# Query and key projections of a float32 encoder layer by seven half-depth products in place of eight

### What does this kernel compute?

```python
def mixer_block(h, w_in, ...):                     # h: 512 + 64 normed tokens x 1024
    proj = h @ w_in
    aq, ak, av, bq, bk, bv, bglr, bog, cz, cxbc, cdt = jnp.split(proj, offsets, axis=-1)
    q, k, v = heads(aq, H_A), heads(ak, H_A), heads(av, H_A)      # 8 heads of 64
    att = band_attention(q, k, v, rel_bias(rel_table, rel), valid)
    # B: gated linear attention from bq, bk, bv;  C: state-space scan from cxbc, cdt
    mixed = jnp.concatenate([att, gla_out, ssm_out], axis=-1)
    return mixed @ w_out, ...                      # then residual, router, 16 experts, norm
```

### Which lines change?

For each block of 128 channels the four results (queries and keys, each for the first and the second half of the tokens) are made from seven products of four depth blocks; before they took eight of that size, as four products of eight depth blocks. The four weight combinations of a block are computed on GpSimd, two blocks in SBUF at a time, and the four token combinations on VectorE once. Products 6, 7 and 4 are summed in PSUM onto the bank that begins with product 1, and product 3 onto product 5; product 2 has its own start. ScalarE moves the bank after products 1, 5, 6 and 4. After 3, 7 and 2 VectorE adds the bank to what lies in SBUF, at set places of its program. Because of the buffers of the sums, the load of the cached keys now stands behind those of the output weights, the load of the relative bias behind the last product, and the output weights load after the last products that read the query and key weights.

```diff
+        QK_ORDER = (1, 5, 6, 3, 7, 2, 4)
+        QK_BEGINS = (1, 5, 2)
+        QK_ADDED = {3: 6, 7: 5, 2: 1}
...
-                for g, nm in ((G_Q, "q"), (G_K, "k")):
-                    landed(g)
-                    w = ring(g, WA)
-                    for n in range(8):
-                        j, half = n // 2, HALVES[n % 2]
-                        o = fill((nm, n), turn_bank())
-                        for k in range(KD):
-                            last = mm(o[:, 0:HALF], w[:, k, j * P:(j + 1) * P], hT[:, k, half], start=(k == 0), stop=(k == KD - 1))
-                            if k == KD - 1:
-                                done(last, (nm, n))
-                                result((nm, n))
+                landed(G_Q)
+                landed(G_K)
+                pe.wait_ge(S("token_sums"), 4)
+                for j in range(WA // P):
+                    at = slice(j * P, (j + 1) * P)
+                    wq, wk, ws = ring(G_Q, WA)[:, :, at], ring(G_K, WA)[:, :, at], wsum[:, j % 2]
+                    factors = {1: (wq[:, NEAR], hT[:, NEAR, HALVES[0]]), 5: (ws[:, 0], xs12[:, 0]), 6: (ws[:, 1], xs12[:, 1]),
+                               3: (ws[:, 2], hT[:, FAR, HALVES[1]]), 7: (ws[:, 3], xs3[:, :, :]),
+                               2: (wq[:, FAR], hT[:, FAR, HALVES[0]]), 4: (wk[:, FAR], xs4[:, :, :])}
+                    for n in QK_ORDER:
+                        o = fill(("qk", j, n), turn_bank())
+                        w, x = factors[n]
+                        if n in (5, 6, 3, 7):
+                            pe.wait_ge(S("weight_sums"), 4 * j + (5, 6, 3, 7).index(n) + 1)
+                        for k in range(KD // 2):
+                            last = mm(o[:, 0:HALF], w[:, k], x[:, k], start=(k == 0 and n in QK_BEGINS), stop=(k == KD // 2 - 1),
+                                      skip_group_check=n not in QK_BEGINS)
+                            if k == KD // 2 - 1:
+                                done(last, ("qk", j, n))
+                                result(("qk", j, n))
                             if k % 2:
                                 yield
                         turn += 1
...
-            filled(sp, ("xT", NT - 1, 1))
-            load(stage[:, :, 0:WA], cache_k[0, 0].rearrange("(c p) h d -> p c (h d)", p=P), "cached_k_in")
...
+            load(stage[:, :, 0:WA], cache_k[0, 0].rearrange("(c p) h d -> p c (h d)", p=P), "cached_k_in")
...
-            filled(pool, ("cst", 1))
-            pool.wait_ge(S("conv_out"), 4)
-            src = bass.AP(tensor=relpos_d.tensor, offset=0, ap=[[1, P], [384, HA], [1, 2 * P]])
-            g.dma_start(bias[:, :, :], src).then_inc(S("bias_in"), 16)
+            def weight_sum(j, n):
+
+                at = slice(j * P, (j + 1) * P)
+                wq, wk, ws = ring(G_Q, WA)[:, :, at], ring(G_K, WA)[:, :, at], wsum[:, j % 2]
+                if j == 0 and n == 0:
+                    filled(pool, ("cst", 1))
+                    pool.wait_ge(S("conv_out"), 4)
+                    pool.wait_ge(S(f"w{G_Q % NSLOT}_in"), w_done(G_Q))
+                    pool.wait_ge(S(f"w{G_K % NSLOT}_in"), w_done(G_K))
+                if j >= 2:
+                    filled(pool, ("qk", j - 2, (5, 6, 3, 7)[n]))
+                if n in (1, 2):
+                    pool.wait_ge(S("weight_sums"), 4 * j + n)
+                a, b, op = ((wk[:, NEAR], wk[:, FAR], ALU.add), (ws[:, 0], wq[:, NEAR], ALU.subtract),
+                            (wq[:, FAR], ws[:, 1], ALU.subtract), (wq[:, NEAR], wk[:, NEAR], ALU.subtract))[n]
+                g.tensor_tensor(ws[:, n], a, b, op).then_inc(S("weight_sums"), 1)
...
                 scaled(xD, A_D).then_inc(S("x_skip"), 1)
+                if i < WA // P:
+                    weight_sum(i, 0)
                 pool.wait_ge(S("ssd_w"), i + 1)
                 scaled(xw, A_W).then_inc(S("x_w"), 1)
                 if i + 1 < NT:
                     decay_q(i + 1, 0)
                     decay_q(i + 1, 1)
+                if i < WA // P:
+                    for n in (1, 2, 3):
+                        weight_sum(i, n)
                 inv_rms(A_YS, A_YR, 2, r, "ssd_mean", i + 1, "ssd_rms")
                 inv_rms(A_GS, A_GR, HB, r, "gla_mean", i + 1, "gla_rms")
+            filled(pool, ("qk", WA // P - 1, 4))
+            src = bass.AP(tensor=relpos_d.tensor, offset=0, ap=[[1, P], [384, HA], [1, 2 * P]])
+            g.dma_start(bias[:, :, :], src).then_inc(S("bias_in"), 16)
...
+            token_sum(xs12[:, 0], hT[:, NEAR, HALVES[1]], hT[:, NEAR, HALVES[0]])
+            token_sum(xs3[:, :, :], hT[:, FAR, HALVES[1]], hT[:, NEAR, HALVES[1]])
+            dve.wait_ge(S("token_sums"), 1)
+            token_sum(xs12[:, 1], hT[:, FAR, HALVES[1]], xs12[:, 0])
...
+            token_sum(xs4[:, :, :], hT[:, FAR, HALVES[0]], xs12[:, 1])
...
+            def add_product(key):
+
+                _, j, n = key
+                drained(dve, ("qk", j, QK_ADDED[n]))
+                o = full(dve, key)
+                dst, half, sc = {3: (qT, 1, DH ** -0.5), 7: (kT, 1, 1.0), 2: (qT, 0, DH ** -0.5)}[n]
+                x = dst[:, j, HALVES[half]]
+                free(v.scalar_tensor_tensor(out=x, in0=o[:, 0:HALF], scalar=sc, in1=x, op0=ALU.mult, op1=ALU.add), key)
+
+            def full_mix(key):
+
+                while added_up[0] < len(adds) and adds[added_up[0]][1] <= began[key]:
+                    add_product(adds[added_up[0]][0])
+                    added_up[0] += 1
+                return full(dve, key)
...
+            filled(dve, ("qk", WA // P - 1, 4))
             dve.wait_ge(S("bias_in"), 16)
```

More of the change, by code:

```diff
@@ L112, in encoder_layer @@
         mixT, mixT_at, e = sb("mixT", [P, KD, TOK])
-        cso, _, e = sb("conv_state_out", [4, 2, CH], at=mixT_at)
-        sto, _, e = sb("ssd_state_out", [PC, 2, 2 * P], at=e)
+        xs12, _, e = sb("token_sums_1_2", [P, 2, KD // 2, TOK // 2], at=mixT_at)
         assert e <= mixT_at + 4 * WA // P * TOK
@@ L120, in encoder_layer @@
         assert e <= mixT_at + 4 * KD * TOK
-        stage, stage_at, _ = sb("stage", [P, 2, D])
+        stage, stage_at, stage_end = sb("stage", [P, 2, D])
+        xs3, _, e = sb("token_sum_3", [P, KD // 2, TOK // 2], at=stage_at)
+        sto, _, e2 = sb("ssd_state_out", [PC, 2, 2 * P], at=stage_at + 4 * (D + WA))
+        assert e <= stage_at + 4 * (D + WA) and e2 <= stage_end
         mixer_at = place[0]
@@ L150, in encoder_layer @@
         assert e <= down_end
+        wsum, _, e = sb("weight_sums", [P, 2, 4, KD // 2, P], at=down_at)
+        assert e <= down_end
         h2T, h2T_at, e = sb("h2T", [P, 2, KD, P], at=down_at + 4 * (FE // P) * D)
@@ L174, in encoder_layer @@
         xrel, _, e = sb("bias_table_long", [HA, 384], at=qT_at + 1056)
-        xlast, _, e = sb("x_last_tile", [P, D], at=e)
+        xlast, xlast_at, e = sb("x_last_tile", [P, D], at=e)
+        assert e <= kT_at
+        cso, _, e = sb("conv_state_out", [4, 2, CH], at=xlast_at)
         assert e <= kT_at
@@ L237, in encoder_layer @@
         rt, rt_at, rt_end = sb("router", [P, 16 * NT * NE])
-        slot_i, _, _ = sb("slot_iota_i", [P, P], I32, at=rt_at)
+        slot_i, _, e = sb("slot_iota_i", [P, P], I32, at=rt_at)
+        xs4, _, e = sb("token_sum_4", [P, KD // 2, TOK // 2], at=e)
+        assert e <= rt_end
         assert base + place[0] <= nc.sbuf_usable_end
@@ L394, in encoder_layer @@
         HALVES = [slice(0, HALF), slice(HALF, TOK)]
+        NEAR, FAR = slice(0, KD // 2), slice(KD // 2, KD)
+        QK_ORDER = (1, 5, 6, 3, 7, 2, 4)
+        QK_BEGINS = (1, 5, 2)
+        QK_ADDED = {3: 6, 7: 5, 2: 1}
         NA = NT * HA
@@ L453, in free, with keys_and_queries_placed @@
             ins.then_inc(S(f"bank{fills[key][0]}_free"), 1)
+        def keys_and_queries_placed(eng):
+            drained(eng, ("qk", WA // P - 1, 2))
+            drained(eng, ("qk", WA // P - 1, 4))
         def values_done(eng, p):
@@ L627, in attention_projections @@
                     turn += 1
-                drained(pe, ("k", 6))
-                drained(pe, ("k", 7))
+                keys_and_queries_placed(pe)
                 for i in range(NT):
@@ L806, in _ @@
             meanwhile_until(("v", 1))
-            while len(behind) < sum(key[0] in ("ogz", "q", "k", "v", "kn") for key in fills):
+            while len(behind) < sum(key[0] in ("ogz", "qk", "v", "kn") for key in fills):
                 meanwhile(1)
-            drained(pe, ("k", 6))
-            drained(pe, ("k", 7))
+            keys_and_queries_placed(pe)
             spare[0] = (2, 3)
@@ L941, in _ @@
                     spare[0] = (2, 2)
-            assert wo_k[NT - 2] == 2 * KD and all(key in dict(behind) for key in fills if key[0] in ("ogz", "q", "k", "v", "kn"))
+            assert wo_k[NT - 2] == 2 * KD and all(key in dict(behind) for key in fills if key[0] in ("ogz", "qk", "v", "kn"))
             def places(part, lo, hi):
@@ L1169, in _ @@
             load(rb[:, NG:NG + NE], bc(re_b, NE), "router_in")
```

(74 more changed lines are left out.)

### Where does the old version spend its time?

The page is one execution under the profiler, slowest core; times in us unless marked ns, Lnnn a source line. Parts: engine busy times, 40 slices in busy tenths (PEclk is TensorE's granted clock), DMA queues, the critical chain, the costliest instruction groups (busy, mean ns, idle before and its releaser), DMA issues.

```text
span 565.4 us, 8744 instructions
## 1 busy us (share of the span) xinstructions
PE 534.0 (94%) x3220; PEld 296.8 (52%) x3220; DVE 268.3 (47%) x813; ACT 163.5 (29%) x441; POOL 99.6 (18%) x133
## 2 busy tenths in 40 slices
PE   3999999999999999999999999996999999999982
PEld 2877774556888876444555556554333333333320
DVE  1242455777777654434456564364452232312127
ACT  5412254333333221233444343212111121111213
POOL 4000002434232321100000000101122222221113
PEclk9999999999999999999999999995899999999997
DMA  8933006004003100580654020656499999998464
GB/s 301 367 86 120 30 2 223 0 2 150 0 2 109 41 2 2 189 323 20 225 183 170 1 113 37 190 239 223 113 415 380 395 374 374 373 376 325 101 192 171
DMA packets 38319, 98.10 MB, mean 173 GB/s; under 512 B 8703, under 2 KB 10930, under 8 KB 38246
## 3 DMA queue, kind: packets, MB, share of 16 engines
q1 hardware_dynamic: 30392, 78.25, 37.8%
q0 software_dynamic: 3984, 11.48, 7.7%
q10 hardware_dynamic: 3902, 7.82, 3.9%
HBM read 84.99 MB, written 16.55 MB: 180 GB/s over the span
## 4 chain that ended last, share of the span: by engine, by line
PE 93%; DVE 2%; issue 1%; ACT 1%; DMA 1%; SPq 0%; POOL 0%; DVEq 0%; POOLq 0%; ACTq 0%
PE bank L1006 16%; PE bank L606 11%; PE bank L898 10%; PE bank L499 8%; PE bank L1029 8%; PE bank L621 5%; PE bank L592 5%; PE bank L514 3%; PE bank L695 3%; PE bank L843 2%; PE bank L862 2%; PE bank L988 2%; PE bank L826 2%; PE bank L505 1%; PE bank L882 1%
## 5 line engine op out<-in xcount | busy, mean ns | idle before, releaser
L1006 PE MATMUL bank<-gate_up,expert_xT 128*32 128x512 f32 x384 | 74.8, 623 | 0.0
L606 PE MATMUL bank<-hT,weight_ring 128*128 128x288 f32 x256 | 70.5, 412 | 0.0
L1006 PE MATMUL bank<-weight_ring,expert_xT 128*32 128x512 f32 x384 | 67.8, 603 | 0.7 <-issue 0.7
L898 PE MATMUL bank<-weight_ring,mixT 128*128 128x512 f32 x128 | 60.0, 602 | 0.0
L606 PEld LDWEIGHTS bank<-hT,weight_ring 128*128 128x128 f32 x256 | 46.9, 190 | 12.0 <-issue 1.5
L1303 POOL TENSOR_TENSOR small<-small 128x1 f32<-128x1 f32 (+5 forms) x25 | 19.9, 798 | 174.4 <-DVE small L1869 174.3
L499 PE MATMUL bank<-hT,weight_ring 128*128 128x288 f32 x192 | 47.3, 407 | 0.6 <-ACT gla_v L1487 0.6
L1029 PE MATMUL bank<-down,expert_hiddenT 128*32 128x512 f32 x312 | 43.8, 595 | 0.9 <-ACT expert_hiddenT L1790 0.9
L499 PEld LDWEIGHTS bank<-hT,weight_ring 128*128 128x128 f32 x192 | 36.2, 190 | 10.9 <-issue 1.1
L1006 PEld LDWEIGHTS bank<-weight_ring,expert_xT 128*32 128x32 f32 x384 | 16.9, 111 | 35.1 <-issue 33.7
L898 PEld LDWEIGHTS bank<-weight_ring,mixT 128*128 128x128 f32 x128 | 22.5, 190 | 21.2 <-issue 20.6
(11 more groups left out here) (357 smaller groups left out, 849.4 us busy)
## 6 DMA issues: line engine op xcount, KB each, us to landing
down<-in_exp_w_down SPq DMA_DIRECT2D x13, 1024.0 KB, 20.1
weight_ring<-in_w_in SPq DMA_DIRECT2D x5, 2048.0 KB, 8.5
gate_up<-in_exp_w_gate SPq DMA_DIRECT2D x16, 512.0 KB, 13.3
gate_up<-in_exp_w_up SPq DMA_DIRECT2D x16, 512.0 KB, 14.8
weight_ring<-in_exp_w_gate SPq DMA_DIRECT2D x16, 512.0 KB, 13.9
weight_ring<-in_exp_w_up SPq DMA_DIRECT2D x16, 512.0 KB, 15.7
weight_ring<-in_w_out SPq DMA_DIRECT2D x2, 2048.0 KB, 8.0
down_ring<-in_exp_w_down SPq DMA_DIRECT2D x3, 1024.0 KB, 21.1
```

Of the source, the lines that this page charges most:

```text
L606: last = mm(o[:, 0:HALF], w[:, k, j * P:(j + 1) * P], hT[:, k, half], start=(k == 0), stop=(k == KD - 1))
L898: last = mm(bank[3][0:ROWS[i], 0:512], mixT[:, k, T0[i]:T0[i] + ROWS[i]], ring(G_WO0 + hf, 512)[:, k, :], start=(k == 0), stop=(k == KD - 1))
L1006: last = mm(o[t, :], xgT[:, q % 2, k, t], w[:, k], start=(k == 0), stop=(k == KD - 1))
```

### How fast was the old version?

| | |
|---|---|
| median of the timed runs | 565.69 us |
| span of the profiled execution | 565.4 us |
| TensorE matmul busy | 534.0 us, 94% |
| VectorE busy | 268.3 us, 47% |
| ScalarE busy | 163.5 us, 29% |
| GpSimd busy | 99.6 us, 18% |
| TensorE's share of the chain that ended last | 93% |
| VectorE, GpSimd busy from 140 to 160 us | 14.69 us, 6.31 us |

### Faster or slower?

The edit cost 2.0% of the run time.

The kernel after takes 577.15 us (median of 4 runs, 575.94 to 577.94), against 565.66 us for the kernel before on the same chip: a ratio of 1.0198 (1.0183 to 1.0213), 2% slower. The profiled execution has a span of 574.3 us, 8.9 us above that of before.

What follows compares the result with a forecast made beforehand. TensorE was taken to bound the kernel where the change acts, busy throughout 140 to 260 us. The sum was 565.7 - 8.8 + 4 + 3 = 563.9 us, between 558.5 and 571, with a chance of 0.50 of faster.

Steps and rivals of the forecast that it cites:

- the two places where time comes back: GpSimd sums delaying work on four tiles, 4 us in all, and the earlier first attention scores, 3 us.
- the term of 4 us for four tiles with sums: GpSimd's sixteen sums slow VectorE, and TensorE waits for both: about 1 us on each of four tiles.
- The start of the attention: Scores come 7.13 us earlier and, with the softmax, run into VectorE's casts and wait for a late bias load: 3 us.
- the value block: Sixteen value matmuls before the first attention scores, 7.13 us, forecast to disappear as value pieces come earlier.
- The clock: TensorE's clock halves for some 13 us after the wait at the first scores: 6.5 us lost, time about 570 us.
- The 8.8 us of removed work: On TensorE, 32 of 256 query and key projection records, one eighth, go away: 8.8 us saved.

### Why was the prediction wrong?

The forecast was 563.9 us, a small gain, and the kernel took 577.15, above the whole range of 558.5 to 571. The removed work and the two places where time comes back were named rightly. The first of these places was mis-sized by a factor of three, and at the second the forecast named the wrong engine.

**The main cause: the weight sums on GpSimd delay VectorE at the end of each token tile, and the new additions put TensorE behind that.** With the sixteen sums cut to four elements and everything else kept, the kernel took 566.62 us, a ratio of 0.9989 to the kernel before where the full change has 1.0198: 11.8 us. Of this, 1.8 us in the profile are waits for GpSimd itself, which was late with `ssd_x_w`. Operations of VectorE that read two operands from SBUF last until shortly after GpSimd's sum ends. The gate operation takes 1756 ns with the sums, 685 ns before and 684 ns with the sums cut. Operations that read PSUM were not held: of the twenty decays, some of them beside a sum, none took over 347 ns, and none over 346 before. None of the twelve additions ran beside a sum; one that ran beside another GpSimd operation took 0.44 us, as the others did. The Trainium skill, page SBUF — State Buffer, section "Who interferes with whom", states that a VectorE instruction with two SBUF inputs contends with a GpSimd instruction that reads SBUF, over an exclusive port pair that is held for the whole instruction; the trace agrees with 1756 against 685 ns, and with a sum that is itself stretched from 1.27 to 1.72 us.

**The step that failed** was the term of 4 us for four tiles with sums. It rested on one stretched multiply, 0.81 us for 0.28, and took the cost as about 1 us a tile. At those tile ends TensorE lost 2.1, 6.7, 2.0 and 2.5 us, 13.3 in all. Three things were missing from the term. The three later sums of a tile stand back to back where VectorE has its longest operations on SBUF and no idle time: three of those operations grew by 3.0 us together in the second tile. TensorE needs the addition after a product to have its bank free one product later, and VectorE makes the two additions of a tile's end only behind all of that tile's normalisations, which is the 4.2 us wait. And the clock fell after it: eight records took 3.65 us, not 2.10. Not all of the 13.3 us is due to the sums: in the fourth tile 1.9 us is a wait for ScalarE, and 1.1 us of that wait stayed with sums and additions both out.

**Together the two causes cost more than the sum of each alone.** With ScalarE moving the banks out in place of the additions, and the sums kept, the ratio is 1.0076. With both gone it is 0.9959. So the sums cost 11.8 us beside the additions and 6.6 us without them (1.0076 to 0.9959), and the additions 6.9 us beside the sums and 1.7 us without them. In the kernel before, with its bank order that waits for no addition, sums of the same size cost 2.6 us (569.49 us, ratio 1.0046). Why they cost 4 us more under the new products, additions or not, was not isolated.

**The start of the attention** was forecast to take 3 us, through VectorE's casts and a late bias load. The size was near by luck, since the engine was another. TensorE waited 3.1 us for ScalarE, which moves the last mixer outputs behind eight store issues; VectorE's memset waited for the state stores in that time, but TensorE's wait ended with ScalarE's move. (In the trace of the kernel before, the idle time ahead of those casts is put down to issue and not to the stores.) With the value block put back in front of the scores the kernel took 574.11 us, ratio 1.013, 3.8 us less. That is less than the 4.6 us of the wait and the slow records behind it, as 2.7 us of new waits came up between the attention steps.

**The clock** was named as the way to the slower side, with 6.5 us. It did fall after both of the long waits, of 4.20 and 3.11 us, to a mean of 0.66 over 5 us each time. The levels are 1.2 and 2.4 GHz. At the first place twelve records took 1.8 us more than at full clock (3.65 and 1.42 us, not 2.10 and 1.13). At the second the second scores began 5.54 us after the first, and 4.05 us after them with the block put back, which is 1.5 us. It was a part of the loss and not the cause.

**The 8.8 us of removed work** is real: the records' busy time fell by 6.4 us, although some of those left ran at the low clock. But even without sums and additions and with the value block in place, the kernel took 562.96 us, 3.7 us less than before. The rest went where pieces had filled TensorE's time. The last tile became 0.9 us shorter, where 1.7 us (8.8 less the block of 7.13) were counted, as a step there went from 1.53 to only 1.42 us. TensorE waited 1.1 us for ScalarE to free a bank: the new order comes back to each bank after half as much work, and ScalarE's move stood behind four store issues. Waits of 2.7 us came between the attention steps, for the key transposes above all. The few tenths that remain were not isolated, and neither was the changed order of the loads, which all kernels with the new products have.

### What carries over to other kernels?

When work moves to GpSimd, ask what VectorE does at that moment: here each sum of 1.3 to 1.7 us that GpSimd read from SBUF took 1.07 us from a VectorE gate operation with two SBUF operands. Sums beside VectorE's waits or its work on PSUM should cost less; no run here moved them there. A product scheme with fewer matmuls that chains through the same two banks halves the time that the emptying engine has; a bank that is freed by an operation behind a long unrelated run made TensorE wait 4.2 us here. Filler matmuls that are removed take with them the time that they hid, so look at what else ran under each of them.

### What did the runs show that was not expected?

- Two delays that cost 6.6 us (the sums without the additions) and 1.7 us (the additions without the sums) cost 13.5 us together (1.0198 to 0.9959).
- ScalarE's store issues hold up its moves: four issues of the state's store took 1.74 us on ScalarE's queue, and both moves that TensorE waited for, 1.9 and 3.1 us, stood behind such issues.
- Behind two waits of TensorE the clock fell, and the records there cost 1.8 and 1.5 us more than the waits themselves. The second of these waits came back at 3.1 us with the sums cut, and the second scores then began 7.1 us after the first, 3.1 us later than at full clock (4.05 us).
